# Order of probability copies and exponentials on ScalarE, and GpSimd's flag branches ahead of its wait, in a streaming encoder layer

## The diff under test

In the attention step ScalarE's two calls trade places: the copy of pair a-3 is issued ahead of the exponential of pair a. In the tail GpSimd reads the flag and branches first, and waits inside the branch for the stores and the destinations, where it waited ahead of the branch. TensorE's wait for the last stores, ahead of the residual products, is gone.

```diff
--- before.py
+++ after.py
@@ -1236,8 +1236,6 @@
 
             pe.wait_ge(s_dg, NT)
             pe.wait_ge(m_yc, NX)
-
-            pe.wait_ge(m_ys[1], 16 * NX // 2)
             for i in range(1, NT):
                 residual(i)
             for i in range(1, NT):
@@ -1448,10 +1446,10 @@
                                ACT.Copy).then_inc(s_yh, 1)
 
             def attend(a):
+                if 0 <= a - AHEAD < NA:
+                    probs_copy(a - AHEAD)
                 if a < NA:
                     probs(a)
-                if 0 <= a - AHEAD < NA:
-                    probs_copy(a - AHEAD)
                 if a - AHEAD == NA - 1:
                     gates(0)
                 if a - AHEAD - 2 >= 0 and (a - AHEAD - 2) % AH == AH - 1:
@@ -1672,11 +1670,10 @@
                     pool.indirect_dma_start(xg[0:CAP, 0, :], None, x1_d, bass.IndirectOffsetOnAxis(ap=stx[0:CAP, 1:2], axis=0)).then_inc(e_g, 16)
                     pool.wait_ge(m_yc, NX + n + 1)
                     pool.tensor_tensor(zcol2[:], zcol[:], zcol[:], ALU.add).then_inc(e_i, 1)
-            for j in range(2):
-                pool.wait_ge(m_ys[j], 16 * NX // 2)
-            pool.wait_ge(s_dest, 1)
-
             def gather_results(rows):
+                for j in range(2):
+                    pool.wait_ge(m_ys[j], 16 * NX // 2)
+                pool.wait_ge(s_dest, 1)
                 for i in range(NT):
                     r = ROWS[i]
                     for c in range(2):
```

## The computation

```python
logits = jnp.einsum('bthd,btjhd->bthj', q, k_sel) * ATT_SCALE
logits = jnp.where(valid[:, :, None, :], logits, -jnp.inf)
p = jax.nn.softmax(logits, axis=-1)
o_att = jnp.einsum('bthj,btjhd->bthd', p, v_sel)
...
y = y + jnp.einsum('nef,efd->nd', h * combine[:, g, :, None], w_down[g])
...
xp = layer_norm(DN_ALPHA * xp + y, ln2_g[l], ln2_b[l])
```

## Where the time went without the edit

| what | value |
|---|---|
| runs | 805.5, 813.16, 815.58 us |
| profiled execution | 807.45 us, span 805.5 us |
| TensorE busy, whole span | 732.9 us (91%) |
| VectorE, ScalarE, GpSimd busy | 557.4, 391.7, 39.8 us |
| 325 to 350 us: TensorE, VectorE, ScalarE busy | 20.23, 22.22, 8.20 of 25 us |
| 350 to 375 us | 22.14, 23.71, 11.63 of 25 us |
| 375 to 400 us | 21.91, 18.71, 12.57 of 25 us |
| 400 to 425 us | 22.67, 18.00, 11.56 of 25 us |
| 440 to 460 us | 20.00, 5.95, 11.45 of 20 us |
| 765 to 785 us: TensorE busy, granted clock | 16.02 of 20 us, 0.77 |

### One profiled run, no edit

How to read it: one execution, slowest core, us unless ns; L and a number is a source line. 1 busy time by engine, 2 the same in 40 slices (tenths; PEclk the granted TensorE clock), 3 DMA queues, 4 the chain that set the end, 5 groups by cost and what they waited for, 6 DMA issues and landing times.

```text
span 805.5 us, 13271 instructions
## 1 busy us (share of the span) xinstructions
PE 732.9 (91%) x5221; PEld 633.5 (79%) x5221; DVE 557.4 (69%) x1027; ACT 391.7 (49%) x651; POOL 39.8 (5%) x39
## 2 busy tenths in 40 slices
PE   5999999999999999888899999999648999999783
PEld 5989999999999999766678989988536777776531
DVE  3244967788751886899774366474886999998637
ACT  4347762458426333334545631310326888887502
POOL 0000000000000000000000000000010000100064
PEclk8999999999999999999999999999859999999977
DMA  8332222130331424215020594570667999999573
GB/s 232 113 112 65 63 83 59 50 124 11 89 128 58 157 79 139 91 66 164 15 69 31 210 337 128 126 256 26 239 235 219 363 382 371 388 366 379 178 235 118
DMA packets 95407, 131.96 MB, mean 164 GB/s; under 512 B 10672, under 2 KB 77232, under 8 KB 95344
## 3 DMA queue, kind: packets, MB, share of 16 engines
q1 hardware_dynamic: 87632, 106.98, 40.0%
q0 software_dynamic: 3360, 12.06, 4.7%
q10 hardware_dynamic: 4352, 12.06, 3.8%
HBM read 111.13 MB, written 19.81 MB: 163 GB/s over the span
## 4 chain that ended last, share of the span: by engine, by line
PE 65%; DVE 14%; DMA 7%; ACT 7%; issue 6%; SPq 1%; POOL 0%; ACTq 0%; DVEq 0%; POOLq 0%
PE pp L827 26%; PE pw L1169 10%; PE pp L1025 5%; PE pp L1192 4%; PE pp L807 3%; PE pw L885 2%; DMA wgu<-in_w_up_dram 2%; ACT w_hi L1261 2%; DVE w_lo L1714 2%; DMA xtok<-in_x_prompt_dram 1%; PE pw L994 1%; PE pp L1155 1%; DVE Lm L1903 1%; PE pw L1060 1%; PE pw L1233 1%
## 5 line engine op out<-in xcount | busy, mean ns | idle before, releaser
L827 PE MATMUL pp<-x_hi,w_hi 128*128 128x288 f32 (+1 forms) x608 | 187.8, 309 | 2.6 <-DVE w_lo L1714 1.2
L827 PE MATMUL pp<-x_lo,w_hi 128*128 128x288 f32 (+1 forms) x608 | 179.5, 295 | 0.0
L827 PE MATMUL pp<-x_hi,w_lo 128*128 128x288 f32 (+1 forms) x608 | 179.3, 295 | 0.0
L827 PEld LDWEIGHTS pp<-x_hi,w_hi 128*128 128x128 f32 (+1 forms) x608 | 114.9, 189 | 10.4 <-issue 7.4
L827 PEld LDWEIGHTS pp<-x_lo,w_hi 128*128 128x128 f32 (+1 forms) x608 | 113.8, 187 | 0.2
L827 PEld LDWEIGHTS pp<-x_hi,w_lo 128*128 128x128 f32 (+1 forms) x608 | 113.7, 187 | 0.0
L1714 DVE TENSOR_TENSOR w_lo<-w_raw,w_hi 128x2048 fp32r<-128x2048 f32 (+1 forms) x30 | 67.1, 2236 | 42.4 <-ACT w_hi L1261 42.2
L2156 DVE TENSOR_TENSOR glo<-wgu,ghi 128x1024 fp32r<-128x1024 f32 x64 | 76.7, 1220 | 4.1 <-ACT ghi L1537 4.0
L1537 ACT ACTIVATE ghi<-wgu 128x1024 fp32r<-128x1024 f32 x64 | 65.6, 1055 | 3.8 <-DMA wgu<-in_w_up_dram 3.8
L1261 ACT ACTIVATE w_hi<-w_raw 128x2048 fp32r<-128x2048 f32 (+1 forms) x30 | 56.0, 1865 | 5.1 <-ACT gring L1297 4.1
L1169 PE MATMUL pw<-ghi,xTh 128*112 128x512 f32 x128 | 52.2, 408 | 6.4 <-issue 6.4
(11 more groups left out here) (339 smaller groups left out, 1594.9 us busy)
## 6 DMA issues: line engine op xcount, KB each, us to landing
w_raw<-in_w_in_dram SPq DMA_DIRECT2D x23, 1024.0 KB, 5.8
wgu<-in_w_gate_dram SPq DMA_DIRECT2D x16, 1024.0 KB, 12.9
wgu<-in_w_up_dram SPq DMA_DIRECT2D x16, 1024.0 KB, 15.1
wd<-in_w_down_dram SPq DMA_DIRECT2D x16, 1024.0 KB, 14.4
ys_d<-ysb ACTq DMA_DIRECT2D x16, 448.0 KB, 6.6
gates_d<-gring ACTq DMA_DIRECT2D x16, 288.0 KB, 2.1
w_raw<-in_w_out_dram SPq DMA_DIRECT2D x4, 1024.0 KB, 6.5
gates_early<-gates_d SPq DMA_DIRECT2D x4, 576.0 KB, 4.3
```

Of the source, the lines that this page charges most:

```text
L827: mm = pe.matmul(pp[0:wide, b, 0:HT], lw, rx, start=(k == 0 and y == 0), stop=(k == last and y == 2))
```

## On the chip

Run time went down by 1.1%.

| | before | after |
|---|---|---|
| median | 810.37 us (805.5 to 815.58, 4 runs) | 802.62 us (800.2 to 805.38, 4 runs) |
| profiled execution | 807.45 us, span 805.5 us | 800.2 us, span 798.3 us |

The ratio is 0.9893, with a 95% interval of 0.9859 to 0.9926. On 810.37 us that is 8.7 us less (6.0 to 11.4).

The account below looks back on a forecast made before the run. The prediction took TensorE to set the pace in attention, with VectorE limiting its first 50 us after the change. 5 us there plus 3.5 in the tail, about 8.5 off 813.16, gave 804.5 us, between 796 and 812.

Parts of the forecast that it names:

- Half of the transposes' idle time comes back, 5 us, since VectorE becomes the limit: Attention: of TensorE's 10.8 us idle before the transposes, half returns, 5 us; VectorE, busy about 46 of the first 50 us, limits.
- The gain reaches the end: Behind attention: TensorE is busy nearly throughout and later stages' loads wait on its progress, so attention's gain should reach the end.
- The tail gives 3 to 4 us: Tail: 2.66 us of issue before GpSimd's first gather and some 0.5 us of branches move into the wait; 3 to 4 us.
- The clock gives another 1 us: Tail: TensorE's 3.98 us idle ahead of the products shortens; if the clock then stays high, they gain another 1 us or so.
- TensorE's dropped wait is worth nothing: Tail: dropping TensorE's wait gains nothing, since its first weights waited for VectorE's scaling too.
- The way in which the kernel could have become slower: Attention: exponentials behind copies delay VectorE, 0.4 us for each of 40 head tiles; 16 us lost against 3.5 won, about 825 us.

## Afterwards

### Why the prediction was right

The forecast was 804.5 us on a median of 813.16, which is 0.9894 of it; the measured ratio was 0.9893 (0.9859 to 0.9926), and 802.62 us lies in the range of 796 to 812. That the two agree to the fourth digit is luck: the interval is 6.0 to 11.4 us less. But the two terms, 5 us in attention and 3.5 in the tail, were also measured one by one, at 5.7 and 3.3 us, each to within 2.2 us.

**The main cause.** TensorE sets the pace in attention, and it was held at the transposes because ScalarE's copy, which empties the one bank for transposed probabilities, stood behind an exponential that waited for VectorE's masking. With the copy first, TensorE's idle time ahead of the transposes fell from 11.2 to 2.3 us and the stage from 117.5 to 111.3 us. The exchange alone took 5.7 us off the kernel (ratio 0.993, 0.9904 to 0.9957), and passing GpSimd's branches ahead of its wait, alone, 3.3 us (ratio 0.9959, 0.9932 to 0.9986). Together that is 9.0 us; the whole change gave 8.7. In a kernel whose attention code was as before the stage took 117.3 us, so its length repeats to 0.2 us.

**Half of the transposes' idle time comes back, 5 us, since VectorE becomes the limit: right in the sum, with other parts.** The stage gained 6.2 us. Of the 11.2 us of idle time ahead of the transposes 8.9 came back and not half, and 5.2 us were lost again at another place. VectorE did take over as the limit, in the first 50 us as forecast, but not at the instructions that were named. The forecast pointed to the transposes' weight loads waiting for normalised rows; that wait shrank, from 9.0 to 4.2 us. The new wait is at the logits, whose bank VectorE's masking must empty first: 1.8 us before, 7.0 us after, of which 5.9 in the first 50 us of the stage. With VectorE's search for the top scores of two token tiles left out, that wait was nil, and the exchange shortened the stage from 107.4 to 101.6 us. Here is the stage before, as one stretch: its length, then the busy us (and instructions) of TensorE, its weight loads, VectorE, ScalarE and GpSimd, then the granted clock, the DMA share and GB/s.
```profile
330.50:448.00 117.50, 104.13 (x809) 81.90 (x808) 87.58 (x260) 57.40 (x155) 0.00 (x0) 0.99 0.22 74
```
And the same stretch after:
```profile
328.40:439.70 111.30, 101.99 (x810) 82.12 (x809) 87.78 (x260) 58.73 (x155) 0.00 (x0) 0.98 0.24 79
```
TensorE rests 117.5 - 104.13 = 13.4 us before and 111.3 - 101.99 = 9.3 us after. That is 4.1 of the 6.2 us. The other 2.1 us are in its busy time, with the number of instructions the same (809 and 810) and the clock no higher (0.99 and 0.98). In the two kernels without VectorE's search it is the same, 102.04 against 99.99 us, both at a clock of 1.00. The single matmuls are no shorter (those of line 827, the gate projection, took 329, 298 and 297 ns on average before and after), so their records overlap more. That this is because TensorE stops less often is argued, and the forecast had no such term.

**Which steps count.** In an even step TensorE computes the logits of two heads first, and ScalarE's exponential waits for them to be masked; the copy behind it was late for the transposes of the next, odd step, ahead of which stood at least 8.7 of the 11.2 us of idle time. With the exchange at even steps alone the stage took 112.4 us, at odd steps alone 116.6 us, and in the latter TensorE rested no less than before (13.8 against 13.4 us). The forecast had not told the steps apart.

**The gain reaches the end: right.** The exchange alone shortened the stage by 6.2 us and the kernel by 5.7. The profiled pair suggests otherwise, since the experts' products took 151.4 us before and 154.3 after. But with GpSimd's branches alone, which leave all of this code as it was, they took 755.1 - 600.1 = 155.0 us, and over all kernels but the one before 153.2 to 156.1 us. The profile before is the lowest of the eight. From the fifth of the stage's gathers of tokens on, the spacing is 9.5 us in all; what differs is the way from the third to the fifth, 19.8 us in the profile before and 21.7 to 22.8 us in the other seven. TensorE's granted clock is 0.50 when this stage starts, and in the seven, after it has risen, it falls back to 0.50 once more. Over the first 20 us of the experts' products it was 0.92 before, 0.79 after, 0.76 with GpSimd's branches alone and 0.74 with the exchange alone, and the eight lengths of the stage fall in the order of these clocks, from 151.4 to 156.1 us. So the 2.9 us go with the clock's course at the start of this stage, and kernels without the exchange have them too. One thing stays open: in the pair without VectorE's search, one execution each, the stage gained 5.8 us and the kernel 1.8.

**The tail gives 3 to 4 us: right.** The forecast took 2.66 us of idle issue ahead of GpSimd's first gather, and some 0.5 us more, for the cost of its flag branches, and it was. The gathers moved by 2.45 us and not by about 3, since 0.77 us of idle issue stay ahead of the first. With the branches passed during the wait, the first gather started 0.8 us after the store had landed, in both kernels with this order (the whole change, and GpSimd's part alone), and 3.1 to 3.3 us after in the six with the old one. The end followed the landing by 38.4 and 38.8 us in the first group and by 40.7 to 42.6 us in the second, means 38.6 and 41.7. The Trainium skill ("Runtime: NRT & Kernel Launch", section "Instruction fetch mechanics") says that a taken branch to code outside the pages already fetched must wait for a fetch from memory. The trace agrees, and adds a size, which the page does not give: behind the last branch stood 2.5 to 2.7 us in which the engine waited for nothing else, and they vanished when nothing hung on them. In all six kernels with the old order one transfer of 8 KB in an instruction queue falls in this gap; it starts 0.6 to 0.9 us behind the last branch and ends 1.5 to 1.6 us ahead of the gather. In the two with the new order there is none in the gap, and one more about 3 us behind the early branches, at 721.9 and 730.0 us. Which engine such a transfer serves is not recorded, so that it is this one that GpSimd waited for is argued from its place. The Trainium skill gives about 108 ns for a compare-and-branch ("Advanced Engine Details and Errata", section "Control Flow Timing"); as an estimate, two of them passed early would be worth 0.2 us. The trace records each of the two with 0.04 us, and from landing to gather the kernel after takes 2.45 us less.

**The clock gives another 1 us: right at the end of the kernel, too small at the products.** TensorE's products started after 2.7 to 4.1 us of rest on the lower clock, 1.2 GHz (six kernels), and after 0.8 to 0.9 us of rest on the higher, 2.4 GHz (two). This is the stretch of the first products in the profile before, with the same columns (the clock as a share of 2.4 GHz):
```profile
777.10:781.00 3.90, 3.90 (x5) 1.81 (x6) 2.40 (x8) 1.31 (x2) 2.43 (x3) 0.50 1.01 391
```
And after:
```profile
770.70:774.40 3.70, 3.70 (x9) 1.75 (x10) 1.65 (x8) 1.53 (x2) 2.12 (x3) 1.00 1.02 384
```
Before, five matmuls in 3.9 us at 0.50; after, nine in 3.7 us at 1.00. The first 16 products took 8.65 to 10.16 us in the six kernels with the long rest and 7.11 us in the two with the short one, so 1.5 to 3.0 us less. That the shorter rest keeps the clock up is read from eight profiles, and the rest was not varied by itself. Not all of it arrives. Counted from the landing of the store, these products start 2.2 us sooner on average and end 4.6 us sooner (after 21.6 to 23.5 us in the six, after 17.9 and 18.0 us in the two), and the kernel ends 3.1 us sooner, so about 1 us beyond the shift: behind them the chain runs through VectorE's statistics and scalings of the last layer norm, one tile after the other.

**TensorE's dropped wait is worth nothing: as far as the traces go, right.** Before the change the profile names the store as what released the first of the residual products, at 764.40 us, 0.14 us behind its landing, and VectorE's scaling ended at 764.21. After the change TensorE started the residual products at 759.69 us, 0.22 us ahead of the landing of the store at 759.91, so the wait would have held it by that much, against an idle time of 0.91 us behind it. With the wait kept and GpSimd's branches alone, the products behind were no later against the gathers (0.8 us of idle time against 0.91). Dropping it alone was not tried.

**The way in which the kernel could have become slower did not come.** It had VectorE wait for the sums of exponentials that now come later. Such a wait exists: VectorE's reciprocal of the sum waited for ScalarE for 0.3 us before and 2.4 us after, against the 16 us that the forecast gave as the price of it (0.4 us for each of 40 head tiles, for which it named no row). The exponential of a pair is needed only a step later, and VectorE has its selection to do in between; with the search for the top scores left out the same wait was 5.4 us.

### What to carry to other kernels

In an in-order queue, put the call whose input is already on its way, and which empties a buffer that the pacing engine waits for, ahead of the call that waits for fresh data; look for the step in which that data is late. Of the idle time that such an exchange removes, take off what the next engine in line will hold back: here the idle time fell from 13.4 to 9.3 us, and 7.0 us of what is left were waits for VectorE. Branches that depend on a flag known early belong ahead of the last wait, since their time (here 2.45 us from landing to gather) is then spent while the engine rests anyway.

### What the runs showed of the hardware

- The way from a met wait through two flag branches to GpSimd's first gather took 3.07 to 3.33 us in six kernels, of which 2.48 to 2.74 us stood behind the last branch, with one 8 KB transfer in an instruction queue in them. With the branches passed earlier it took 0.79 and 0.80 us, and the transfer was not there.
- In the tail, products that followed a rest of 2.7 to 4.1 us started on 1.2 GHz, and those that followed 0.8 to 0.9 us on 2.4 GHz. A gap that is shortened upstream pays a second time there, 1.5 to 3.0 us over 16 products.
- Stages with the same code differ between executions: the time to the first masking was 328.3 to 330.5 us, the experts' products 151.4 to 156.1 us, the longer the lower the granted clock over their first 20 us (0.92 to 0.74). A pair of profiles is to be cut at common instructions before a difference of 3 us is put down to anything.
